# A ten-stage transformer kernel on one core: key chain, table loads, output products and the normed residual reordered

## What was changed

`add_normed` multiplies the branch by the row of gains, in halves of 512 columns, on VectorE while ScalarE squares the other half; one instruction then scales by the reciprocal root and adds to `x`. In both attentions six instead of three chunks of output weights are loaded at the start, the first two output steps are split by token tile, with tile 0 ahead of the transposes of group N-2, and step 3 is placed ahead of the last outputs. In the sparse attention four staging buffers replace two. In the latent attention `up_kv(2)` is issued one chunk earlier with fewer waits, the part of `k_rstd` behind the root goes after the last chunk, the roots of the queries are taken apart from the rest of `q_rstd`, with `load_table` for Sqrt and Exp around them, and the first group's maximum goes ahead of the rest of `q_rstd`.

```diff
         def add_normed(done, row):

             sa = small[:, 0:NT]
-            roots, added = [], []
-
-            @block.scalar
-            def _(_e):
-                for t in range(NT):
-                    A.wait_ge(*done[t])
-                    al(A.activation(htok[:, t, :], acc[:, t, :], ACT.Square, accum_out=sa[:, t:t + 1]).then_inc(act.sem, 1))
+            half_sums = small[:, 8:8 + 2 * NT]
+            halves_of = [slice(0, 512), slice(512, D)]
+            unread = hT_[:, :].rearrange("p (t d) -> p t d", t=NT)
+            added, squared, scaled, roots = [], {}, {}, []
+            def multiply(t, a, after):
+
+                @block.vector
+                def _(_e):
+                    V.wait_ge(*row)
+                    V.wait_ge(*after)
+                    Ring.row_free = scaled[t, a] = dve.count(V.tensor_tensor(
+                        htok[:, t, halves_of[a]], acc[:, t, halves_of[a]], rowb[:, halves_of[a]], ALU.mult).then_inc(dve.sem, 1))
+
+            def square(t, a, after):
+
+                @block.scalar
+                def _(_e):
+                    A.wait_ge(*after)
+                    squared[t, a] = act.count(A.activation(unread[:, t, halves_of[a]], acc[:, t, halves_of[a]], ACT.Square,
+                                                           accum_out=half_sums[:, 2 * t + a:2 * t + a + 1]).then_inc(act.sem, 1))
+
+            def root(t):
+
+                @block.vector
+                def _(_e):
+                    V.wait_ge(*squared[t, 1])
+                    scaled[t, 2] = dve.count(V.tensor_tensor(sa[:, t:t + 1], half_sums[:, 2 * t:2 * t + 1],
+                                                             half_sums[:, 2 * t + 1:2 * t + 2], ALU.add).then_inc(dve.sem, 1))
+
+                @block.scalar
+                def _(_e):
+                    A.wait_ge(*scaled[t, 2])
                     roots.append(act.count(A.activation(sa[:, t:t + 1], sa[:, t:t + 1], ACT.Sqrt, bias=eps_col,
                                                         scale=1.0 / D).then_inc(act.sem, 1)))

-            @block.vector
-            def _(_e):
-                V.wait_ge(*row)
-                for t in range(NT):
+            def add(t):
+
+                @block.vector
+                def _(_e):
                     V.wait_ge(*roots[t])
                     vl(V.reciprocal(sa[:, t:t + 1], sa[:, t:t + 1]).then_inc(dve.sem, 1))
-                    Ring.row_free = vl(V.scalar_tensor_tensor(htok[:, t, :], acc[:, t, :], sa[:, t:t + 1], rowb[:, :],
-                                                              ALU.mult, ALU.mult).then_inc(dve.sem, 1))
-                    added.append(dve.count(V.tensor_tensor(x[:, t, :], x[:, t, :], htok[:, t, :], ALU.add).then_inc(dve.sem, 1)))
+                    added.append(dve.count(V.scalar_tensor_tensor(x[:, t, :], htok[:, t, :], sa[:, t:t + 1], x[:, t, :],
+                                                                  ALU.mult, ALU.add).then_inc(dve.sem, 1)))
+
+            multiply(0, 1, done[0])
+            square(0, 0, done[0])
+            multiply(0, 0, squared[0, 0])
+            square(0, 1, scaled[0, 1])
+            root(0)
+            multiply(1, 1, done[1])
+            square(1, 0, done[1])
+            add(0)
+            multiply(1, 0, squared[1, 0])
+            square(1, 1, scaled[1, 1])
+            root(1)
+            add(1)
             return added

         def add_gated(done, row):
...

-            def product(self, k, after=()):
+            def product(self, k, after=(), tiles=range(NT)):

...
                     E.wait_ge(*self.w_at[k])
-                    for t in range(NT):
+                    for t in tiles:
                         for h in range(2):
...
                                 self.done.append(p)
-                    self.w_free[k % 3] = self.p_free[k % 4] = [p]
+                    if NT - 1 in tiles:
+                        self.w_free[k % 3] = self.p_free[k % 4] = [p]

...
             hdv = ar.take(2 * P).rearrange("p (f n) -> p f n", f=2)
-            raw = [ar.take(T) for _ in range(2)]
+            raw = [ar.take(T) for _ in range(4)]
             kcx = ar.take(2 * 32).rearrange("p (g o c) -> p g o c", g=2, o=2)
...
             def swap(kv, half):
-                dst, g0, z = (kc2, vc2)[kv], 2 * half, raw[half]
+                dst, g0, z = (kc2, vc2)[kv], 2 * half, raw[2 * kv + half]

...
                     if c < 4:
-                        dst, g0, z = (kc2, vc2)[c // 2], 2 * (c % 2), raw[c % 2]
-                        if c >= 2:
-                            A.wait_ge(swapped[0], 64)
+                        dst, g0, z = (kc2, vc2)[c // 2], 2 * (c % 2), raw[c]
                         A.activation(dst[low, g0, :], bt[low, :], ACT.Copy)
...
             steps = OutSteps("w_ns_out", 8, oT, H_AT, (pair_at, qx_at + 8192, k_at))
-            steps.load_to(3)
+            steps.load_to(6)
             br_ = Region(H_AT + 12288, W_AT + 24576)
...
             for n in range(N + 4):
+                if n == N:
+                    for k in range(2):
+                        steps.product(k, [s_free[N - 2]], [0])
                 if 2 <= n < N + 2:
...
                     for k in range(2):
-                        steps.product(k, [s_free[N - 1], s_free[N - 2]])
+                        steps.product(k, [s_free[N - 1]], [1])
                 if n == N + 1:
                     steps.product(2)
+                if n == N + 2:
+                    steps.w_high(3)
+                    steps.w_low(3)
+                    prepare_out(3)
+                    steps.product(3)
                 if n < N:
...
             ready = [(act.sem, act.n), (dve.sem, dve.n), (pe.sem, pe.n)]
-            done = out_project(steps, ready, nxt, feed, 3)
+            done = out_project(steps, ready, nxt, feed, 4)
             return add_normed(done, row_point), None
...
                         E.wait_ge(*at["row"])
-                    if n >= 2:
-                        for c in (3, 4, 5):
-                            for point in at["freed", c]:
-                                E.wait_ge(*point)
+                    for c in ((), (), (3, 4), (5,))[n]:
+                        for point in at["freed", c]:
+                            E.wait_ge(*point)
                     if n == 3:
...

-            def k_rstd():
+            def k_mean():

...
                     at["k_root"] = act.count(A.activation(rk, ss, ACT.Sqrt, bias=eps_col, scale=1.0 / 96).then_inc(act.sem, 1))
+
+            def k_rstd():

...
                     k_squares(1)
-                    k_rstd()
-                    split_kv(3)
-                if c == 5:
                     turn_tables()
                     up_kv(2)
+                    split_kv(3)
+                    k_mean()
+                if c == 5:
                     keep_v(2)
...
             steps = OutSteps("w_mla_out", 8, oT, q_at, (lat_at, kt_at + 8192, H_AT))
-            steps.load_to(3)
+            steps.load_to(6)
             projected = (pe.sem, pe.n)
...

-            def q_rstd():
+            def q_roots():

...

+            def q_rstd():
+
                 @block.vector
...

+            k_rstd()
             split_q(0)
...
             up_kv(3)
+            lat_roots(2, 384)
             keep_v(3)
-            lat_roots(2, 384)
             split_q(1)
...

+            def largest(n):
+
+                @block.vector
+                def _(_e):
+                    V.wait_ge(*scored[n])
+                    at["largest"] = dve.count(V.tensor_reduce(st[:, 16 * (n % 3):16 * (n % 3) + 4], score_view(n), AXX,
+                                                              ALU.max).then_inc(dve.sem, 1))
+
             def exponentials(n):
...
                 by = rq[:, 16 * t + 4 * g:16 * t + 4 * g + 4]
-
-                @block.vector
-                def _(_e):
-                    V.wait_ge(*scored[n])
-                    vl(V.tensor_reduce(mx, view, AXX, ALU.max).then_inc(dve.sem, 1))
+                if n:
+                    largest(n)
+
+                @block.vector
+                def _(_e):
+                    V.wait_ge(*at["largest"])
                     at["max"] = dve.count(V.scalar_tensor_tensor(mx, mx, -1.0, by, ALU.mult, ALU.mult).then_inc(dve.sem, 1))
...
             scores(0)
+            load_table(ACT.Sqrt)
             sum_q(7)
+            q_roots()
+            load_table(ACT.Exp)
+            largest(0)
             q_rstd()
             for n in range(N + 4):
+                if n == N:
+                    for k in range(2):
+                        steps.product(k, [s_free[N - 2]], [0])
                 if 2 <= n < N + 2:
...
                     for k in range(2):
-                        steps.product(k, [s_free[N - 1], s_free[N - 2]])
+                        steps.product(k, [s_free[N - 1]], [1])
                 if n == N + 1:
                     steps.product(2)
+                if n == N + 2:
+                    steps.w_high(3)
```

(5 more changed lines are left out.)

## What the kernel has to compute

```python
def rms_norm(x, g):
    y = x * lax.rsqrt(jnp.mean(x * x, axis=-1, keepdims=True) + NORM_EPS)
    return y * g

# first block: the branch is normed before it is added
x = x + rms_norm(m, mix_post_g[layer])
x = x + rms_norm(conv_ffn(h, ...), ffn_post_g[layer])

def nsa_layer(h, ...):            # sparse attention: 16 heads of 64, 3 branches
    ...
    return o @ w_out              # 1024 x 1024

def mla_mixer(h, ...):            # latent attention: 16 heads, 96 for q and k, 64 for v
    q_lat, kv_lat, k_pe = jnp.split(h @ w_in, [384, 640], axis=-1)
    q = (rms_norm_2(q_lat, q_norm_g) @ w_uq).reshape(b, s, 16, 96)
    kv = (rms_norm_2(kv_lat, kv_norm_g) @ w_ukv).reshape(b, s, 16, 128)
    k_nope, v = jnp.split(kv, [64], axis=-1)
    k = jnp.concatenate([k_nope, broadcast(k_pe)], axis=-1)
    q, k = rms_norm_2(q, q_head_g), rms_norm_2(k, k_head_g)
    q, k = apply_rope_tail(q, cos, sin), apply_rope_tail(k, cos, sin)
    o = blocked_attention(q, k, v)
    return o @ w_out              # 1024 x 1024
# second block: x = x + mod_gate * y
```

## The kernel as it stood

| | |
|---|---|
| median of 3 runs | 2041.5 us (2040.52 to 2044.64) |
| profiled execution | 2039.28 us, span 2037.5 us, granted TensorE clock 0.968 |
| busy share of the span | TensorE 93%, weight loads 85%, VectorE 70%, ScalarE 58% |
| chain that ended last | TensorE 84%, VectorE 9%, ScalarE 5%, issue 2% |
| largest lines of the chain | L994 36%, L1010 17% (feed-forward), L696 8%, L781 5% (output steps) |
| sparse attention's end, 540 to 605 us, TensorE's waits | L2504 on L2468 2.0, L2504 on L2517 1.2, L781 on L751 2.1 us |

### Its profile

The page is one execution under the profiler, slowest core; times in us unless marked ns, Lnnn a source line. Parts: engine busy times, 40 slices in busy tenths (PEclk is TensorE's granted clock), DMA queues, the critical chain, the costliest instruction groups (busy, mean ns, idle before and its releaser), DMA issues.

```text
span 2037.5 us, 35927 instructions
## 1 busy us (share of the span) xinstructions
PE 1887.6 (93%) x14638; PEld 1735.3 (85%) x14638; DVE 1425.1 (70%) x2154; ACT 1171.8 (58%) x2047; POOL 12.7 (1%) x25
## 2 busy tenths in 40 slices
PE   6897899989989998999899999999989997889998
PEld 6886899888769997999889867899989996868998
DVE  5676777664768777877777676877787776465555
ACT  5544656664756656655676675555565555554332
POOL 0000000020000000000000000000000000000000
PEclk9998999989989998999999999899999998989999
DMA  8302666355047664888334402688778863124551
GB/s 318 114 4 106 211 226 239 119 186 187 2 178 252 237 207 179 317 293 290 137 133 157 165 1 105 253 290 289 252 255 288 290 231 124 52 92 157 186 186 52
DMA packets 96182, 374.96 MB, mean 184 GB/s; under 512 B 5779, under 2 KB 6419, under 8 KB 95251
## 3 DMA queue, kind: packets, MB, share of 16 engines
q1 hardware_dynamic: 95376, 372.15, 51.2%
q10 hardware_dynamic: 640, 0.52, 0.1%
HBM read 371.08 MB, written 1.05 MB: 183 GB/s over the span
## 4 chain that ended last, share of the span: by engine, by line
PE 84%; DVE 9%; ACT 5%; issue 2%; DMA 0%; ACTq 0%; DVEq 0%; SPq 0%
PE psum L994 36%; PE psum L1010 17%; PE psum L696 8%; PE psum L781 5%; PE psum L977 2%; PE psum L526 2%; DVE buf L597 2%; PE psum L1612 1%; PE psum L654 1%; DVE htok L2838 1%; PE psum L2948 1%; PE psum L3396 1%; PE psum L2456 1%; DVE x_res L490 1%; DVE htok L489 1%
## 5 line engine op out<-in xcount | busy, mean ns | idle before, releaser
L994 PEld LDWEIGHTS psum<-buf,buf 128*128 128x128 f32 x6048 | 741.9, 192 | 9.3
L994 PE MATMUL psum<-buf,buf 128*128 128x256 f32 x6048 | 745.7, 283 | 0.0
L1010 PE MATMUL psum<-buf,buf 128*128 128x512 f32 x1584 | 383.6, 391 | 2.2 <-DVE buf L1059 2.2
L1010 PEld LDWEIGHTS psum<-buf,buf 128*128 128x128 f32 x1584 | 289.3, 188 | 57.8 <-DVE buf L1059 3.0
L892 DVE TENSOR_TENSOR buf<-ring,buf 128x1024 fp32r<-128x1024 f32 x264 | 311.1, 1220 | 10.0 <-DVE modT L948 7.5
L886 ACT ACTIVATE buf<-ring 128x1024 fp32r<-128x1024 f32 x264 | 262.9, 1044 | 4.1 <-DVE hT L2548 2.2
L696 PE MATMUL psum<-buf,buf 128*128 128x256 f32 x1944 | 245.9, 286 | 8.7 <-DVE buf L597 8.2
L696 PEld LDWEIGHTS psum<-buf,buf 128*128 128x128 f32 x1944 | 237.8, 193 | 14.4 <-DVE buf L597 12.9
L908 DVE TENSOR_TENSOR buf<-ring,buf 128x1024 fp32r<-128x1024 f32 x132 | 161.6, 1225 | 86.3 <-ACT buf L903 86.3
L903 ACT ACTIVATE buf<-ring 128x1024 fp32r<-128x1024 f32 x132 | 139.4, 1056 | 87.7 <-PE psum L1010 85.1
L597 DVE TENSOR_TENSOR buf<-ring,buf 128x1024 fp32r<-128x1024 f32 x97 | 118.7, 1233 | 91.9 <-ACT buf L591 84.7
(11 more groups left out here) (431 smaller groups left out, 2054.8 us busy)
## 6 DMA issues: line engine op xcount, KB each, us to landing
ring<-in_w_ffn SPq DMA_DIRECT2D x88, 1536.0 KB, 6.6
buf<-in_w_mod SPq DMA_DIRECT2D x144, 512.0 KB, 4.5
ring<-in_w_conv SPq DMA_DIRECT2D x44, 1536.0 KB, 6.5
ring<-in_w_ssd_in SPq DMA_DIRECT2D x16, 1536.0 KB, 6.5
ring<-in_w_hy_in SPq DMA_DIRECT2D x7, 1536.0 KB, 18.1
ring<-in_w_ns_in SPq DMA_DIRECT2D x7, 1536.0 KB, 7.3
ring<-in_w_ssd_out SPq DMA_DIRECT2D x5, 1536.0 KB, 6.8
ring<-in_w_cmp SPq DMA_DIRECT2D x4, 1024.0 KB, 5.1
```

The costliest lines, as they stand in the source:

```text
L994: ins = E.matmul(b[:, g * T:(g + 1) * T], w[:, wa, g, k, :], h[:, ha, k, :], start=k + n_ == 0, stop=k == KC - 1 and n_ == 2)
L1010: ins = E.matmul(acc[:, t, g * 512:(g + 1) * 512], hr[z][:, ha, t * P:(t + 1) * P], wd[z][:, wa, g * 512:(g + 1) * 512], start=j == 0 and ...
```

## Measured

Change in run time: -0.42%.

The changed kernel took 2034.15 us (median of 6 runs, 2033.13 to 2035.76) beside 2042.97 us for the kernel before (6 runs): a ratio of 0.9958, 95% interval 0.9948 to 0.9969, or 6 to 11 us faster. Its profiled execution took 2034.30 us.

The account below looks back on a forecast made before the run. TensorE, busy 93% of the span, was taken as the bound, with gains only in its waits or lower-clock stretches. Terms summed to 17.5 us, taken as 15 for new waits: 2026.5 us, between 2018 and 2036 us.

Parts of the forecast that it names:

- The normed residual: Four ends in `add_normed`: a shorter chain, halved square and multiply, scaling joined with add; 0.8 us each, 3.2 us together.
- The key chain: Latent attention: the 7.5 us wait before `up_kv(2)` goes, but only 3.5 us of it counted as gain.
- a new stall would open before the queries: Latent attention, before `up_q(0)`: some 4 us of waiting for the scaling and split of the query weights.
- The tables: Latent attention, 3.7 us wait before the second scores: 1.5 us saved, as the maximum no longer follows the query roots.
- The output steps: Ends of both attentions: tile 0 products and step 3 fill TensorE's waits; 4.5 and 1.8 us latent, 3 us sparse.
- The 1.9 us that were read out of 24 output matmuls: End of latent attention: 24 output matmuls took 7.42 us, 1.9 us above twice the 2.77 us of 12; counted as gain.
- The way to a slower end: Both attentions: work put ahead delays last transposes and output copies by 2.8 and 2.3 us; 2050 us; slower, chance 0.05.

## Looking back

### Why the prediction was right in its direction and too large in its sum

The forecast was 2026.5 us, 15 us faster, out of a sum of 17.5 us; measured were 8.8 us. TensorE's pauses were the right place to look: the busy sums of the engines did not change, and the gain came from shorter pauses and from the clock behind them. The main cause of the measured gain is in two parts. The shorter `add_normed` is worth 3.2 us: with the old one put back alone the kernel took 2037.38 us instead of 2034.15. Latent attention is worth about 3.1 us: from the last transposes of its own norm to those of the next layer's it took 150.17 us before and 147.10 us after, and 147.00 us with the old output blocks. Some 1.9 us of it are the earlier key products and the query tables; that is read from the traces, up to the last outputs ahead of the output steps, and neither was put back alone. The other 1.2 us are the clock in the output steps: with the old order of these steps and everything else new, the eight transposes behind an unchanged 3.1 us wait took 1.06 instead of 1.94 us, and the 24 output matmuls behind them 7.11 instead of 7.42 us.

These 6.3 us lie at the lower end of the measured interval (6 to 11 us). The rest was not placed: the profiled executions differ by 5.0 us only. That the total reached more than half of the forecast is in part luck. The terms of the output steps, 9.3 of the 17.5 us, brought nothing, and clock gains that no term counted, 1.4 us at the start of the sparse attention and 1.2 us at the end of latent attention, stand for a part of them.

**The normed residual: forecast 3.2 us, measured 3.2 us.** The chain of one fell from 6.96 to 6.13 us and the pause of TensorE behind it by 0.75 us three times and 0.90 us once. The clock came in addition: the sparse attention behind the first convolutional layer began at a granted clock of 0.99 instead of 0.84, which was worth about 1.4 us there; with the old `add_normed` put back it began at 0.83 again. That the run times give just the 3.2 us is therefore partly luck, as the shorter pauses alone add up to it; the first convolutional layer, for one, became only 0.3 us shorter.

**The key chain: forecast 3.5 us, measured 1.4 us by the end of the first query products.** That a new stall would open before the queries was right: 4.8 us, waiting for the split of the query weights, behind the scaling of the keys. The queries began 3.9 us earlier in the stage. What was left out of the term is the clock: their first 54 matmuls ran at a granted 0.70 and took 9.16 us, where the kernel before, which had stalled earlier, ran them at 1.00 in 6.66 us. The chain before and after:

```profile
1735.01 6.66 PE psum L3396 x54
```

```profile
1729.32 9.16 PE psum L3441 x54
```

That returned 2.5 us. With TensorE kept busy through the stall by repeated products the queries started no sooner, but took 6.73 us; the stage was 3.78 us shorter and the kernel took 2030.3 us. So the stall was sized about right, and the half clock behind it cost the gain.

**The tables: forecast 1.5 us, measured about 0.8 us at the first exponentials.** The maximum did leave the chain, but the load of the table for Exp stepped into it. In the kernel before the same load (1.28 us, from 1765.18 us) ran beside VectorE's work on the roots and the maximum, which ended later and so hid it. The chain of the changed kernel, from the roots of the queries to the exponentials:

```profile
1761.37 0.62 ACT small L3503 x2
1762.00 1.28 ACT L450
1763.30 0.21 ACT small L450
...
1763.69 2.30 ACT buf L3577 x8
```

The load takes 1.28 us and the small activation that asks for it 0.21; both stand behind the root in ScalarE's queue. VectorE had the scaled maximum ready at 1763.17 us, and the exponentials started at 1763.69. The Trainium skill ("ScalarE: Activation LUTs", section "What ACT_TABLE_LOAD costs") gives about 1.283 us for the load and about 1.38 us of drain beside it. The load agrees with the trace; no such drain shows in this chain, where the next activation starts 0.02 us after the load, and the measurement decides.

**The output steps: forecast 4.5 and 1.8 us in latent attention and 3 us in the sparse one, measured nothing.** This is the step that failed. With the old output blocks alone put back, latent attention took 147.00 us and with the new ones 147.10 us; the sparse attention took 177.91 and 179.63 us, and the whole kernel 2030.26 us, 3.9 us less than the changed one. With the old `add_normed` put back instead, and the new blocks and staging buffers kept, the sparse attention took 181.77 us, beside 181.83 us in the kernel before. The forecast counted each gap of TensorE as time that earlier matmuls could take over. But the gap belongs to a split on VectorE that stands, in queue order, behind the copy of the last outputs, and that copy waits for TensorE. Putting step 3 ahead gave the same 2.1 us wait to step 4; in latent attention the splits of the next layer then added 1.5 us before step 5. The tile 0 product of step 1 came too late to fill the pause, because its own activations were split only 3.4 us after the tile 0 product of step 0 had started; with its splits placed one group earlier the two products ran without a gap and latent attention was 1.6 us shorter, at 145.50 us. The sums of the waits were 5.2 us with the old blocks and 5.8 with the new in latent attention, 3.3 and 3.1 in the sparse one. With the weights of steps 4 and 5 split ahead of the last copies, the waits at the end of latent attention fell from 3.6 to 1.7 us, that stage became 1.98 us shorter and the kernel took 2029.26 us: the order of VectorE's queue was the limit. The Trainium skill ("PSUM — Partial Sum Buffer", section "Engine vs sequencer instructions") calls the queues of ScalarE and VectorE strictly first in, first out. The trace agrees: a split whose high part was ready at 1808.46 us started at 1813.39, right behind the copy and one other split.

The 1.9 us that were read out of 24 output matmuls taking 7.42 us were no wait at all but the clock, granted at 0.72 over them: at the end of the sparse attention of the same kernel 24 such matmuls took 5.71 us at 1.00. With the new order the first 24 still took 7.2 us in three pieces. (The forecast's 4.5 us were 1.9 and 2.8 us, which add up to 4.7.)

**What stays open.** Why the old output blocks leave the sparse attention 1.7 us shorter is shown as far as the clock: 1.00 in its last steps against 0.87. Why the clock fell in one and not in the other is not shown, since both had a 2.1 us pause just ahead. With that pause filled by transposes the clock was 1.00 too, but the tail was shorter by 0.5 us only, as the next wait grew. Why the run times with the old blocks are 3.9 us lower is open beyond these 1.7 us.

**The way to a slower end** that was named, delays of the last transposes and copies by the work put ahead, does not show in the waits, and a slower end of 2050 us did not come; its milder form, a gain given back as a new wait, is what happened. Whether the reordered blocks cost something beyond that is not shown, though the kernel was faster without them.

### What to carry to other kernels

A gap on the busiest engine is closed by what releases it, so before work is moved into a gap, look at the queue of the engine that the gap waits for: if the releasing instruction stands behind one that itself waits for the busy engine, the gap only moves to the next step. Price a stall with the matmuls behind it, as the granted clock of the windows view shows them; here a 4.8 us stall cost another 2.5 us in the products after it. Put a part back alone before its share of a gain is believed.

### What the runs showed of the hardware

The clock behind a pause costs time of its own, here half as much as the 4.8 us pause itself. 54 matmuls of 128x256 took 6.66 us at a granted clock of 1.00 and 9.16 us at 0.70, and useless products in the pause ahead of them, which let nothing start sooner, brought them back to 6.73 us and made the kernel 3.9 us faster. Pauses of the same 2.1 us at the end of the sparse attention were followed by the half clock, 1.2 GHz, in the kernel before and in the changed one (granted 0.51 at first), and by the full 2.4 GHz (1.00) with the old output blocks and the rest new. So the length of the last pause alone does not tell whether the clock falls, and differences of 1 to 2 us between two orders of the same work can be the clock's alone.
